# Norm sums on all partitions, the ple unit behind the norm chain, the last gate columns in halves, and unread matmuls

**Trace summary.** One profiled execution on the slowest core, in us unless ns is written; L12 is line 12 of the kernel. 1 busy time (PEld: TensorE's weight loads), 2 busy tenths in 40 slices (PEclk: granted clock), 3 DMA queues, 4 the chain that ended last, 5 costly groups with the idle time before them and its releaser, 6 DMA issues.

```text
span 406.0 us, 5582 instructions; the slowest of 8 cores (400.5 to 406.0 us)
## 1 busy us (share of the span) xinstructions
PE 370.6 (91%) x2296; PEld 219.0 (54%) x2296; DVE 100.7 (25%) x238; ACT 104.4 (26%) x222; POOL 21.3 (5%) x32
## 2 busy tenths in 40 slices
PE   4288999999999999999999999999999987676895
PEld 3066673765747474747747674767744433232542
DVE  3566302432242314030232122323000110000301
ACT  3741525043142404032133123323111100000200
POOL 0394100000000000000000000000000000000000
PEclk9759999999999999999999999999999999999799
DMA  8999999999999999999999999999999999999960
GB/s 202 322 333 348 333 346 337 345 335 341 342 338 312 354 346 338 345 333 341 343 335 334 344 333 346 341 341 341 341 338 339 341 342 339 344 341 340 346 226 29
DMA packets 19175, 132.10 MB, mean 325 GB/s; under 512 B 2128, under 2 KB 2640, under 8 KB 3664
## 3 DMA queue, kind: packets, MB, share of 16 engines
q1 hardware_dynamic: 19152, 131.76, 95.8%
HBM read 131.49 MB, written 0.26 MB: 325 GB/s over the span
## 4 chain that ended last, share of the span: by engine, by line
PE 74%; DMA 17%; DVE 4%; SPq 1%; ACT 1%; issue 1%; DVEq 0%
PE acc L816 36%; DMA w_st<-w_stream 17%; PE acc L820 9%; PE acc L821 8%; PE acc L822 8%; PE tp L888 6%; DVE w_lo L578 1%; PE sc L910 1%; PE sc L920 1%; PE yv L947 1%; PE tp L984 1%; PE tp L1021 1%; DVE window L586 1%; DVE neg_tri L588 1%; PE yv L937 1%
## 5 line engine op out<-in xcount | busy, mean ns | idle before, releaser
L816 PE MATMUL acc<-w_st,h_own 128*64 128x512 f32 x512 | 122.7, 613 | 7.3 <-DMA w_st<-w_stream 7.3
L816 PEld LDWEIGHTS acc<-w_st,h_own 128*64 128x64 f32 x512 | 33.9, 139 | 65.7 <-issue 61.9
L820 PE MATMUL acc<-hT,w_hi 128*128 128x256 f32 x160 | 46.6, 292 | 3.3 <-DVE w_lo L578 3.3
L578 DVE TENSOR_TENSOR w_lo<-w_st,w_hi 128x512 fp32r<-128x512 f32 x72 | 45.9, 698 | 4.5 <-ACT w_hi L448 4.2
L821 PE MATMUL acc<-hT,w_hi 128*128 128x256 f32 x160 | 45.6, 285 | 0.0
L822 PE MATMUL acc<-hT,w_lo 128*128 128x256 f32 x160 | 45.5, 284 | 0.0
L888 PEld LDWEIGHTS tp<-fold,chunk 128*128 128x128 f32 x256 | 31.8, 195 | 20.3 <-issue 19.4
L816 PE MATMUL acc<-w_st,gates 128*64 128x512 f32 x128 | 30.7, 601 | 11.6 <-DMA w_st<-w_stream 11.6
L448 ACT ACTIVATE w_hi<-w_st 128x512 fp32r<-128x512 f32 x72 | 39.2, 620 | 5.7 <-DMA w_st<-w_stream 5.7
L820 PE MATMUL acc<-w_hi,hT 128*128 128x256 f32 x128 | 36.7, 287 | 0.0
L820 PEld LDWEIGHTS acc<-hT,w_hi 128*128 128x128 f32 x160 | 31.0, 194 | 10.2 <-issue 10.2
(11 more groups left out here) (142 smaller groups left out, 242.5 us busy)
## 6 DMA issues: line engine op xcount, KB each, us to landing
w_st<-w_stream SPq DMA_DIRECT2D x121, 1024.0 KB, 17.6
w_st<-w_stream SPq DMA_DIRECT2D x4, 512.0 KB, 17.1
xr<-x_rest SPq DMA_DIRECT2D x2, 768.0 KB, 11.8
own_sb<-x_own SPq DMA_DIRECT2D x1, 538.5 KB, 3.5
small_sb<-small SPq DMA_DIRECT2D x1, 256.0 KB, 12.7
out_y<-gated SPq DMA_DIRECT2D x2, 128.0 KB, 1.7
values_mem<-w_f SPq DMA_DIRECT2D x1, 64.0 KB, 14.1
p_sb<-p_own SPq DMA_DIRECT2D x1, 64.0 KB, 13.8
```

Source lines behind the costliest of these rows:

```text
L578: dve.tensor_tensor(w_lo[:, u % RING, piece(i)], w_st[:, u % RING, piece(i)], w_hi[:, h % PARTS, piece(i)].bitcast(F32), ALU.subtract).the ...
L816: return pe.matmul(out_[rows, :], lhs, w_st[:, u % RING, cols], start=first, stop=last)
L820: pe.matmul(out_, lhs[0], rhs[0], start=start, stop=False)
```

**Timings so far.**

| | before |
|---|---|
| time, median of 3 runs (lowest to highest) | 407.76 us (406.52 to 408.75) |
| time of the profiled execution | 407.89 us |
| its span, slowest core (all cores) | 406.0 us (400.5 to 406.0) |
| TensorE busy | 370.6 us, 91% |
| VectorE, ScalarE, GpSimd busy | 100.7, 104.4, 21.3 us |
| DMA, mean over the span | 325 GB/s |
| chain that ended last: PE, DMA | 74%, 17% |

**Reference program.**

```python
merged = jax.nn.sigmoid(g_a) * y_a + jax.nn.sigmoid(g_b) * y_b
out = jnp.einsum('bsd,de->bse', merged, w_out[i])
x = x + rms_norm(out, post_norm_g[i])

e = jnp.einsum('bsp,pd->bsd', p[i].astype(x.dtype), w_ple[i])
gate = jax.nn.sigmoid(jnp.einsum('bsd,de->bse', x, w_ple_gate[i]))
x = x + gate * e
```

**Modification.** Each out unit's squares are now summed by one matmul with a full matrix of ones, so that the sums of 256 columns (four tiles of 64 tokens) stand on all partitions; VectorE reduces the four tiles, and GpSimd takes the power of 64 columns on 128 partitions. The diagonal and the spreading matmul are gone. The fold of the last out chunk, the sums and the scaling are placed behind the last out unit, ahead of the ple unit; the folds of ple come two units later. The last gate chunk uses two banks, its last unit is loaded in three pieces and finished in two halves of 256 columns, and each half is evacuated, folded and stored by itself. Behind each ya unit and each out unit but the last two, TensorE runs two matmuls of 512 columns whose result nobody reads. (The declarations of tiles and semaphores are cut.)

```diff
@@ -61,6 +61,9 @@
 HEAVY = {2: ("kb", 0, 0), 4: ("ka", 0, 0), 8: ("vb", 0, 0), 14: ("ka", 1, 0), 19: ("va", 0, 0), 24: ("va", 0, 1),
          30: ("ka", 2, 0), 37: ("ka", 3, 0), 43: ("va", 1, 0), 50: ("va", 1, 1), 54: ("ka", 4, 0), 59: ("ka", 5, 0),
          62: ("va", 2, 0), 67: ("va", 2, 1), 72: ("ka", 6, 0), 75: ("ka", 7, 0), 80: ("va", 3, 0), 82: ("va", 3, 1)}
+LAST_PARTS, LN = 2, N // 2
+LT = LN // P
+LAST_PIECES = (0, UNIT // 2, 3 * UNIT // 4, UNIT)
 LAST_OUT, LAST_GATE = ("out", D_MODEL // N - 1), ("gate", D_HALF // N - 1)
 
 
...
@@ -98,24 +101,24 @@
 
 
 for (_what, _n), _u in sorted(LAST.items(), key=lambda item: item[1]):
-    if _what == "out":
-        _last = _n == D_MODEL // N - 1
+    if (_what, _n) == LAST_OUT:
+        for _task in ("evacuate", "fold", "out_gain", "out_sums"):
+            _place(_u, _task, (_what, _n))
+        _place(_u, "out_scale", 0)
+        for _i in range(D_MODEL // N):
+            _place(_u, "new_sum", _i)
+    elif _what == "out":
         _place(_u, "evacuate", (_what, _n))
         _place(_u + 1, "fold", (_what, _n))
         _place(_u + 1, "out_gain", (_what, _n))
-        _place(_u + (1 if _last else 2), "out_sums", (_what, _n))
-        if _last:
-            _place(_u + 1, "out_mean", 0)
+        _place(_u + 2, "out_sums", (_what, _n))
     elif _what == "ple":
         _place(_u, "evacuate", ("ple", 0))
         for _i in range(GATES):
-            _place(_u, "fold", ("e", _i))
-        _place(_u, "out_scale", 0)
-        for _i in range(D_MODEL // N):
-            _place(_u, "new_sum", _i)
+            _place(_u + 2, "fold", ("e", _i))
     elif (_what, _n) == LAST_GATE:
-        for _task in ("evacuate", "fold", "result"):
-            _place(_u, _task, (_what, _n))
+        for _i in range(LAST_PARTS):
+            _place(_u, "last", _i)
     elif _what in FOLDED:
         _place(_u, "evacuate", (_what, _n))
         _place(_u + 1, "fold", (_what, _n))
...
@@ -210,9 +213,9 @@
         chunk = sb("chunk", [P, FOLD_RING, N])
 
 
-        r_col = sb("r_col", [P, 4])
-        exponent = sb("exponent", [P, 2])
-        diagonal = sb("diagonal", [P, OWN])
+        r_col = sb("r_col", [P, 3])
+        out_r = sb("out_r", [P, 2, OWN])
+        exponent = sb("exponent", [P, OWN])
         ident = sb("ident", [P, P])
         fold = sb("fold", [P, OWN])
         ones = sb("ones", [P, P])
...
@@ -371,13 +378,16 @@
                 if u < U_END - 1:
                     sp.dma_start(w_st[:, u % RING, :], w_stream[u]).then_inc(w_loaded[u % RING], 16)
 
-            for i in range(2):
-                c = slice(i * UNIT // 2, (i + 1) * UNIT // 2)
-                sp.dma_start(w_st[:, (U_END - 1) % RING, c], w_stream[U_END - 1, :, c]).then_inc(last_loaded[i], 16)
-            for n in range(GATES):
+            for i, (c0, c1) in enumerate(zip(LAST_PIECES, LAST_PIECES[1:])):
+                sp.dma_start(w_st[:, (U_END - 1) % RING, c0:c1], w_stream[U_END - 1, :, c0:c1]).then_inc(last_loaded[i], 16)
+            for n in range(GATES - 1):
                 sp.wait_ge(result_ready, n + 1)
                 sp.dma_start(out[:, n, :], gated[:, n, :]).then_inc(stored, 16)
-            sp.wait_ge(stored, 16 * GATES)
+            for i in range(LAST_PARTS):
+                c = slice(i * LT * OWN, (i + 1) * LT * OWN)
+                sp.wait_ge(part_ready, i + 1)
+                sp.dma_start(out[:, GATES - 1, c], gated[:, GATES - 1, c]).then_inc(stored, 16)
+            sp.wait_ge(stored, 16 * (GATES - 1 + LAST_PARTS))
 
 
         @block.gpsimd
...
@@ -433,8 +443,8 @@
                 pool.tensor_copy(log_f_rows[:, :, :, :],
                                  log_f[:, :, 2 * i:2 * i + 2].unsqueeze(3).broadcast_to([P, NT, 2, OWN])).then_inc(f_rows, 1)
 
-            pool.wait_ge(out_ms, 1)
-            pool.tensor_tensor(r_col[0:OWN, 3:4], r_col[0:OWN, 3:4], exponent[0:OWN, 0:1], ALU.pow).then_inc(pow_ready, 1)
+            pool.wait_ge(out_ms, 2)
+            pool.tensor_tensor(out_r[:, 0, :], out_r[:, 1, :], exponent[:, :], ALU.pow).then_inc(pow_ready, 1)
 
 
         @block.scalar
...
@@ -506,9 +516,26 @@
                     r_ = act.activation(row[:, 3, p:p + 1], sink_sb[:, p:p + 1], ACT.Exp, bias=row[:, 1, p:p + 1])
                 r_.then_inc(exp_done, 1)
 
+            def last_evacuate(i):
+                if i == 0:
+                    f = len(FOLDS)
+                    act.wait_ge(t_done, T_INDEX[FOLDS[f - FOLD_RING]] + 1)
+                act.wait_ge(part_done, i + 1)
+                act.activation(last_chunk[:, i * LN:(i + 1) * LN], bank(*LAST_GATE, i)[:, 0:LN], ACT.Copy).then_inc(part_out, 1)
+
+            def last_gate(i):
+                act.wait_ge(t_done, T_INDEX["last", i] + 1)
+                c = slice(i * LT * OWN, (i + 1) * LT * OWN)
+                act.activation(gated[:, GATES - 1, c], t_bank(("last", i))[:, 0:LT * OWN], ACT.Tanh, scale=0.5).then_inc(part_tanh, 1)
+
             def task(what, n):
                 if what == "evacuate":
                     evacuate(*n)
+                elif what == "last":
+                    last_evacuate(n)
+                    if n:
+                        for i in range(LAST_PARTS):
+                            last_gate(i)
                 elif what == "fold":
                     folded(*n)
                 elif what == "trig":
...
@@ -750,21 +777,29 @@
                     k = slice(n[1] * CT, (n[1] + 1) * CT)
                     dve.tensor_tensor(out_g[:, k, :], tiled(t_bank(n)[:, 0:CT * OWN]),
                                       gain_sb[:, 1, k].unsqueeze(2).broadcast_to([P, CT, OWN]), ALU.mult).then_inc(t_left(n), 1)
-                elif what == "out_mean":
-
+                elif what == "out_scale":
                     dve.wait_ge(sums_done, D_MODEL // N)
-                    mean_square(slice(0, OWN), slice(3, 4), sc[0:OWN, 0:1]).then_inc(out_ms, 1)
-                elif what == "out_scale":
+                    dve.tensor_reduce(out_r[:, 0, :], sc[:, 0:CT * OWN].rearrange("p (k s) -> p s k", s=OWN), axis=mybir.AxisListType.X,
+                                      op=ALU.add).then_inc(out_ms, 1)
+                    dve.wait_ge(out_ms, 1)
+                    dve.tensor_scalar(out_r[:, 1, :], out_r[:, 0, :], 1.0 / D_MODEL, EPS, ALU.mult, ALU.add).then_inc(out_ms, 1)
                     dve.wait_ge(pow_ready, 3)
-                    on_diagonal(diagonal[0:OWN, :], slice(0, OWN), slice(3, 4)).then_inc(diagonal_ready, 1)
-                    dve.wait_ge(out_spread, 1)
                     for i in range(D_MODEL // N):
                         t_read(dve, ("out", i))
                 elif what == "new_sum":
                     k = slice(n * CT, (n + 1) * CT)
-                    dve.tensor_tensor(x_new[:, k, :], out_g[:, k, :], wide(yv[:, 0:OWN], CT), ALU.mult).then_inc(xn_step, 1)
+                    dve.tensor_tensor(x_new[:, k, :], out_g[:, k, :], wide(out_r[:, 0, :], CT), ALU.mult).then_inc(xn_step, 1)
                     dve.wait_ge(xn_step, n + 1)
                     dve.tensor_tensor(x_new[:, k, :], x_new[:, k, :], x_sb[:, k, :], ALU.add).then_inc(xn_ready, 1)
+                elif what == "last":
+                    k = slice((GATES - 1) * CT + n * LT, (GATES - 1) * CT + (n + 1) * LT)
+                    v = tiled(gated[:, GATES - 1, n * LT * OWN:(n + 1) * LT * OWN])
+                    if n == 0:
+                        t_read(dve, ("e", GATES - 1))
+                    dve.wait_ge(part_tanh, n + 1)
+                    dve.scalar_tensor_tensor(out=v, in0=v, scalar=1.0, in1=eT[:, k, :], op0=ALU.add, op1=ALU.mult).then_inc(part_step, 1)
+                    dve.wait_ge(part_step, n + 1)
+                    dve.tensor_tensor(v, v, x_new[:, k, :], ALU.add).then_inc(part_ready, 1)
                 elif what == "result":
                     n = n[1]
                     k = slice(n * CT, (n + 1) * CT)
...
@@ -836,8 +871,10 @@
                 what, n, j = UNITS[u]
                 units = UNITS_OF.get(what, 4)
                 if j == 0:
-                    take_bank(what, n, BANKS_OF.get(what, 1))
+                    take_bank(what, n, LAST_PARTS if (what, n) == LAST_GATE else BANKS_OF.get(what, 1))
                 if what in FOLDED:
+                    if (what, n, j) == ("ya", 0, 0):
+                        pe.wait_ge(y_ready, len(LAST_OF_GROUP))
                     if what in PROJECTED:
                         pe.wait_ge(own_ready, 1)
                         lhs, k0 = h_own, 0
@@ -850,6 +887,27 @@
                     else:
                         pe.wait_ge(y_ready, (2 if what == "ya" else 0) + j + 1)
                         lhs, k0 = yT, SWA_PAIRS if what == "ya" else 0
+                    if u == U_END - 1:
+                        pe.wait_ge(last_loaded[0], 16)
+                        for q in range(LAST_PARTS):
+                            for i in range(UK):
+                                if q and i % 2 == 0:
```

(70 more changed lines are left out.)

**Effect.** Change in run time: +3.9%.

The changed kernel takes 423.84 us (median of 8 runs, 423.02 to 425.32) where the kernel before takes 407.73 us (8 runs, 406.52 to 408.75): ratio 1.0394, 95% interval 1.0373 to 1.0414, or 16.1 us slower. The profiled execution took 423.64 us; its slowest core has a span of 421.9 us, and all cores lie between 419.4 and 421.9.

What follows compares the result with a forecast made beforehand. Bound: weight stream and TensorE in turn to last out unit, then norm, gate units, store. Out 379, evacuation 3.5, power 32.7, sums 1.0: gates 416; units 14.3, folds 3.1, half clock 1.8: 435; span 439 plus 1.9: 440 us, range 403 to 445.

Steps and rivals of the forecast that it cites:

- the price of the power: GpSimd's power of 64 columns before the gates: 509 ns a column over a base of 85 ns, 32.7 us.
- The prediction's other case: GpSimd's power not linear, 1 to 2 us: kernel about 406, or 403 with unread matmuls in idle time; faster, chance 0.25.
- its term for the half clock: In the gate units behind TensorE's idleness: about 1.8 us added for half clock.
- The unread matmuls: 22 pairs on TensorE, about 0.87 us each, 19 us in all; last out unit ends perhaps 5 us later.
- The further idle time: Ahead of the out units: some more TensorE idle time besides their 10.6 us, unsized, to absorb unread matmuls.
- The new order of the tasks: Behind the last out unit: fold ahead of the ple unit, so the chain starts some 3 us earlier.
- The tail: End of the kernel: halved last columns shorten it from 5.4 us to about 4.2.
- The gates from first matmul to last evacuation: Gate stretch from 416 to 435: eight units 14.3 us, folds between them 3.1, half clock about 1.8.

**Why the prediction was right about the direction and wrong about the size.**

The prediction was 440 us and the kernel took 423.84, against 407.73 before. That is slower, as forecast, but by 16.1 us instead of 32.

**The main cause is the power on GpSimd, which grew from one column to 64 and lies on the chain from the out sums to the gates.** It takes 10.56 us instead of 0.54, and TensorE has 1.09 us of work meanwhile. With the power taken of one column only (the norm left out for the other 63) and all else kept, the kernel took 411.89 us, 0.59% more than the kernel before in the same runs instead of 3.94%: 13.7 us are the power's. Of these 10.0 are the operation, and 2.9 are the gates that start at half clock behind the idle time (the first 16 records took 6.54 us, and 3.66 when the power was short); the rest is within the two intervals.

**The step that failed is the price of the power.** The prediction drew a line through two records, 594 ns for one column and 1103 ns for two, and got 32.7 us for 64. In a series of powers of other widths, put into GpSimd's idle time, they follow 0.41 us and 0.157 us a column from 1 to 64 columns (0.708 us at two, 2.90 at 16, 10.55 at 64). The record of two columns was 0.4 us too long, because four subtractions of VectorE ran beside it: in a series of equal two-column powers, those with VectorE idle took 0.69 us, and three that started 0.10 us into such a subtraction took 1.12 or 1.13. The prediction named this as the doubt (two points are few, and VectorE was at work beside the second), but from it drew a power of 1 to 2 us, as if the price hardly grew. The truth was linear with a third of the slope. With 10.56 for 32.7 its sum would have been 418 us. The direction did not hang on the exact price: it would have come out slower even with a power of one column, by 0.59%. The prediction's other case was off as well. A power of 1 to 2 us in its own sum gives 409 to 410 us, or about 407.5 without its term for the half clock, and not the 406 that it named; with a power of 0.54 us the kernel took 411.89.

**The unread matmuls were priced rightly, but too much idle time was set against them.** The prediction put the 22 pairs at 19 us, took off 10.6 us of idle time in the out units and more that was to lie ahead of them, and had the last out unit end 5 us later. The evacuation of the last out chunk came 8.5 us later, close to the plain difference of 8.4. The further idle time was not there: in the 21.00 us that hold the ya units TensorE was busy for 21.00, and in the next 8.00 us it was idle for 1.06. In the out units its idle time went from 10.6 of 39.5 us to none. With the pairs alone left out, that evacuation stood 7.8 us earlier (374.37 instead of 382.18), and the kernel took 415.63 us, a ratio to before of 1.0144 instead of 1.0394 (the interval, 1.0057 to 1.0231, is wide). They bought nothing: the granted clock in that stretch was 1.00 with and without them.

**The new order of the tasks worked.** The prediction gave the fold ahead of the ple unit some 3 us, and that part measured 2.8. With a short power the time from the evacuation to the gates is 5.27 us, against 10.15 before; the other 2.1 of these 4.9 us come from the diagonal and the spreading matmul that are gone and the folds of ple that moved, which the prediction did not price. With the short power and without the pairs the kernel took 407.07 us, a ratio of 0.9944 (0.9923 to 0.9964), or 2.3 us less than the kernel before. It is not more, because the gates then start at 379.6, 4.2 us earlier, but their last unit waits for its weights until 396.3, so that the last evacuation is only 0.6 us earlier.

**The tail was sized well.** The halved last columns were to shorten 5.4 us to 4.2; it became 4.14. The gates from first matmul to last evacuation were put at about 19 us and took 20.3. The half clock in them was put at 1.8 us and was 2.9, which makes up that difference.

The two costs and the gain show once more in the ratios to the kernel before: 1.0394 with everything, 1.0144 without the pairs, 1.0059 with a short power, 0.9944 with neither. The savings overlap, since the weight stream sets a floor under the last of them.

**What to carry to other kernels.**

Before an operation that was one column wide goes on the critical path at full width, price it at that width; a broadcast behind it can be cheaper than the width (here the diagonal and its matmul, worth 2.1 us at most, were dropped for 10 us of power). A slope from two records is worth no more than the conditions of both: look at what every other engine did during each. Work that is meant to keep an engine busy is free only up to the idle time that the engine has from there on, and the granted clock tells first whether there is anything to gain.

**What the runs showed of the hardware.**

- A power of float32 on GpSimd took about 0.41 us and 0.157 us for each column, on 128 partitions and 1 to 64 columns, with no step at 16 columns (2747, 2902 and 3058 ns at 15, 16 and 17).
- VectorE's subtraction of 128x512 with both inputs in SBUF stretched a power of two columns from 0.69 to as much as 1.13 us. The stretch was the larger the earlier in the running subtraction the power started (0.10 us into it 1.12 to 1.13, 0.41 us into it 0.82, 0.53 us into it 0.70), and a power of 64 columns with eight such subtractions beside it took 10.55 us, against 10.56 with none. The Trainium skill, page "SBUF — State Buffer", section "Who interferes with whom", says that a VectorE instruction with two SBUF inputs contends with a GpSimd instruction that reads SBUF. By that rule the trace agrees: the subtraction reads two tiles in SBUF, and the power reads SBUF.
- The granted clock stayed at 1.00 in the out units with TensorE idle for 8.4 of 40.3 us, in ten waits for weights of at most 1.4 us. It fell in a stretch with 1.09 us of work in 10.6, and the first 16 gate records then took 6.54 us instead of 3.66, at a mean of 0.55. The Trainium skill, page "TensorE: Matmul & The Clock Gate", section "What's actually happening", gives two levels, 1.2 and 2.4 GHz. The ratio of 1.8 between these two durations fits a stretch that is nearly all at the lower one.
- In the chain of waits a wait of TensorE for GpSimd that passes through VectorE was shown as "issue" (9.34 us). The chain did not name the largest single cost of this kernel.
